# Compression in the scan stage as rounded passes, keys first, with the pages gathered by GpSimd's queue

## The diff under test

The products of the compression become rounded passes: each operand is split into a part rounded to the fp32r type (ScalarE) and the rest (VectorE), and three passes are summed, both heads side by side in the columns. Keys of all parts are done first, then values. 32 half units have 8 steps of three passes each, 400 columns wide for the parts with the prompt and 256 for the others. The 64 pages are gathered by GpSimd's DMA queue during the projection into a scratch in DRAM; the scan stage loads one part of keys or values at a time from it, into one raw buffer. Weights, pages and the key rows that come first are loaded from within the projection. Of the scan's buffers exp_acs and cb_masked are no longer doubled, and y_skip lies in seg.

```diff
...
+HALF_UNITS = 8 * 2 * N_PARTS // 2
+W_QUARTERS = 4
+QUARTER = PAIR_STEPS * P
+OVERRUN = 2
 SSD_CHUNKS = TOK_TILES
 UNITS_BEHIND = ((1, 0, 1),) + ((2, 1, 1),) * 7
 SAMPLE_UNITS = 2
-OUT_ROUNDS = ((0, POS_COLS, (DEC_BATCH,)), (0, POS_COLS + N_CHUNK, (0, 1)), (1, 0, (2, 3)), (2, 0, (4, 5)),
-              (3, 0, (6, 7)))
-OUT_AT = {10: 0, 13: 1, 18: 2, 26: 3}
-TAKE_AT = {11: 0, 14: 1, 20: 2, 28: 3}
+OUT_AT = {5: 0, 9: 1, 14: 2, 17: 3, 21: 4, 25: 5, 29: 6}
+TURN_AT = {11: 2, 13: 3}
+SECOND_OWN_AT = {11: 2, 12: 3}
...
+    def load(self, sp):
+
+        sp.dma_start(self.w_raw[:, 0], self.i["cmp_w1_0"][:, 0]).then_inc(self.w_landed[0], 16)
+        sp.wait_ge(self.pages_gathered[0], 16 * PART_PAGES)
+        sp.dma_start(self.raw[:].rearrange("p s j r n -> p (s j) (r n)"), self.gathered[0, 0]
+                     ).then_inc(self.pages_landed, 16)
+        sp.dma_start(self.w_raw[:, 1], self.i["cmp_w1_0"][:, 1]).then_inc(self.w_landed[1], 16)
+        sp.dma_start(self.rows[:], self.proj[KV_TILE0, :, 0:SEQ]).then_inc(self.rows_landed, 16)
...
-        grows = sb("exp_acs", [P, 2, H, P])
+        grow = sb("exp_acs", [P, H, P])
+        ends = sb("exp_end", [P, 2, H, 1])
         css = sb("c_scaled", [P, 2, H, P])
-        cbms = sb("cb_masked", [P, 2, 2, P])
-        xss = sb("x_scaled", [P, 2, INNER])
+        cbm = sb("cb_masked", [P, 2, P])
+        xss = early.x_scaled
...
+                def load_pages(m):
+                    kv, part = divmod(m, N_PARTS)
+                    sp.wait_ge(pages_split, 2 * m)
+                    if m < N_PARTS:
+                        sp.wait_ge(pages_gathered[part], 16 * PART_PAGES)
+                    sp.dma_start(raw[:].rearrange("p s j r n -> p (s j) (r n)"), gathered[kv, part]
+                                 ).then_inc(pages_landed, 16)
...
-                    b0 = PARTS[part][-2]
-                    for n in range(2 * PAGES):
-                        at = b0 * PAGES + n
-                        page = sp.value_load(table[0:1, at:at + 1], min_val=0, max_val=n_pool - 1)
-                        slot = ring0 + part % 2 * 2 * PAGES + n
-                        sp.dma_start(pages[:, slot].rearrange("p v r g n -> p (v r g n)"),
-                                     i["cmp_pages"][bass.ds(page, 1)].rearrange("o p c -> (o p) c")
-                                     ).then_inc(pages_landed[part], 16)
...
+                def half_unit(j):
+                    m, hh, later = j // 4, j // 2 % 2, j % 2
+                    w, bank, place, first = 2 * width(m), hp[j // 2 % 2], quarter(j) % W_QUARTERS, first_of(m)
+                    if j in TURN_AT:
+                        turn_rows(TURN_AT[j])
                     if j in OUT_AT:
                         outputs(OUT_AT[j])
-                    if j in (0, 4):
-                        pe.wait_ge(w_landed[kv], 32)
-                    if j >= 2:
-                        pe.wait_ge(hid_read, j - 1)
+                    pe.wait_ge(w_split, quarter(j) + 1)
+                    if j % 2 == 0 and j >= 4:
+                        pe.wait_ge(hid_read, j // 2 - 1)
                     if j == 0:
-                        pe.wait_ge(zeroed, 1)
-                        pe.wait_ge(pos_landed, 16)
-                    if j % PART_UNITS == 0:
-                        pe.wait_ge(pages_landed[part], 2 * PAGES * 16)
-                    pe.matmul(hp[j % 2][:, 0:1 + w], zeros[:, 0:P], zeros[:, 0:1 + w], start=True, stop=False)
-                    for k in range(2 * PAIR_STEPS):
-                        later, r = divmod(k, PAIR_STEPS)
-                        mm = pe.matmul(hp[j % 2][:, 1 - later:1 - later + w].rearrange("p (b n) -> p b n", n=PAGES),
-                                       w1s[:, kv, k, hh * P:(hh + 1) * P],
-                                       pages[:, pages_of(part), kv, r, g, :],
-                                       start=False, stop=k == 2 * PAIR_STEPS - 1)
-                    mm.then_inc(hid_ps, 1)
-
-                def outputs(n):
-
-                    part, first, seqs = OUT_ROUNDS[n]
-                    w, made = len(seqs) * N_CHUNK, hid_of(part)
-                    pe.wait_ge(hid_ready, (part + 1) * PART_UNITS)
-                    if n:
-                        pe.wait_ge(out_ready, n)
-                    for g in range(2):
-                        for hh in range(2):
-                            pe.matmul(op[g * HEAD_DIM:(g + 1) * HEAD_DIM, 0:w], w2s[:, 0, hh, :],
-                                      made[:, 0, hh, g, first:first + w], start=hh == 0, stop=hh == 1)
-                    for b in range(len(seqs)):
+                        pe.wait_ge(cleared, 4)
+                    if own(m) and j % 4 == 0:
+                        pe.wait_ge(own_ready, 2 + 2 * (m // N_PARTS))
+                        pe.wait_ge(pos_split, 1 + m // N_PARTS)
+                    if j % 4 == 0:
+                        pe.wait_ge(pages_split, 2 * m + 2)
+                    for r in range(PAIR_STEPS):
+                        c, k = slice(first + r * w + later, first + (r + 1) * w + later), slice(r * P, (r + 1) * P)
+                        mm = passes(pe, bank[:, 0:w], w_hi[:, place, k], w_lo[:, place, k], pages_hi[:, c], pages_lo[:, c],
+                                    later == 0 and r == 0, later == 1 and r == PAIR_STEPS - 1)
+                    if later:
+                        mm.then_inc(hid_ps, 1)
...
+                def round_weights(q):
+                    if q < 2:
+                        act.wait_ge(early.w_landed[q], 16)
+                    else:
+                        act.wait_ge(w_landed[q % W_QUARTERS], 16 * (q // W_QUARTERS + (q % W_QUARTERS >= 2)))
+                    act.activation(w_hi[:, q % W_QUARTERS], w_raw[:, q % W_QUARTERS], ACT.Copy).then_inc(w_hi_ready, 1)
+
+                def round_pages(m, s):
+                    if m == 0:
+                        act.wait_ge(early.pages_landed, 16)
+                    else:
+                        act.wait_ge(pages_landed, 16 * m)
+                    act.activation(seq_columns(pages_hi, m, s), raw[:, s], ACT.Copy).then_inc(pages_hi_ready, 1)
+
+                def round_own(n):
+                    act.wait_ge(shuffled, n + 1)
+                    act.activation(own_columns(pages_hi, n), turned_rows(n), ACT.Copy).then_inc(own_hi_ready, 1)
...
+                def rest_of_weights(q):
+                    place = q % W_QUARTERS
+                    dve.wait_ge(w_hi_ready, q + 1)
+                    dve.tensor_tensor(w_lo[:, place], w_raw[:, place], w_hi[:, place].bitcast(F32), ALU.subtract
+                                      ).then_inc(w_split, 1)
+
+                def rest_of_pages(m, s):
+                    dve.wait_ge(pages_hi_ready, 2 * m + s + 1)
+                    dve.tensor_tensor(seq_columns(pages_lo, m, s), raw[:, s], seq_columns(pages_hi, m, s).bitcast(F32),
+                                      ALU.subtract).then_inc(pages_split, 1)
+
+                def rest_of_own(n):
+                    dve.wait_ge(own_hi_ready, n + 1)
+                    dve.tensor_tensor(own_columns(pages_lo, n), turned_rows(n), own_columns(pages_hi, n).bitcast(F32),
+                                      ALU.subtract).then_inc(own_ready, 1)
...
+                    m = j // 4 + 1
+                    for s in range(2):
+                        if m < 2 * N_PARTS and j == max(4 * (m - 1) + s, 1):
+                            round_pages(m, s)
...
+                pool.wait_ge(table_landed, 16)
+                for at in range(DEC_BATCH * PAGES):
+                    part, slot = divmod(at, PART_PAGES)
+                    page = pool.value_load(table[0:1, at:at + 1], min_val=0, max_val=n_pool - 1)
+                    pool.dma_start(gathered[:, part, :, slot, :],
+                                   i["cmp_pages"][bass.ds(page, 1)].rearrange("o p (v c) -> (o v) p c", v=2)
+                                   ).then_inc(pages_gathered[part], 16)
...
```

More of the change, by code:

```diff
@@ L1183, in sample_unit, with __init__, scan_and_compress_stage @@
 def sample_unit(b):
-    first = UNITS - SAMPLE_UNITS
+    first = HALF_UNITS - SAMPLE_UNITS
     return range(first + b, first + b + 1) if b < SAMPLE_UNITS else range(0)
-def scan_and_compress_stage(core, i, o, nat, dt, dta, xc, y, proj, scratch, kc, vc, n_pool, v_stored):
+class EarlyLoads:
+    def __init__(self, nc, place, i, proj, gathered, pages_gathered):
+        self.i, self.proj, self.gathered, self.pages_gathered = i, proj, gathered, pages_gathered
+        self.place = place
+        at = lambda name, shape, offset, dt=F32: nc.alloc_sbuf_tensor_at(name, shape, dt, offset=place + offset)
+        weights, pages = [P, W_QUARTERS, QUARTER], 4 * 2 * PAGES * 2 * PAIR_STEPS * PAGES
+        self.w_raw = at("cmp_w_raw", weights, 0)
+        self.w_lo = at("cmp_w_lo", weights, 0, F32R)
+        self.raw = at("cmp_raw_pages", [P, 2, PAGES, 2 * PAIR_STEPS, PAGES], 4 * W_QUARTERS * QUARTER)
```

(174 more changed lines are left out.)

209 lines of the change are left out of this document (116 added, 93 removed).

## The computation

```python
CMP_BLOCK, CMP_STRIDE, CMP_HIDDEN, PAGE_SIZE, NSA_KV_HEADS, HEAD_DIM = 32, 16, 256, 128, 2, 64

def compress(rows, pe, w1, w2):
    bsz, L = rows.shape[:2]
    r = CMP_BLOCK // CMP_STRIDE
    nch = L // CMP_STRIDE
    n_cmp = nch - r + 1
    chunks = rows[:, :nch * CMP_STRIDE].reshape(bsz, nch, CMP_STRIDE, NSA_KV_HEADS, HEAD_DIM)
    pe_r = pe.reshape(r, CMP_STRIDE, HEAD_DIM)
    w1_r = w1.reshape(r, CMP_STRIDE, HEAD_DIM, CMP_HIDDEN)
    hid = jnp.einsum('bnsgd,sdh->bngh', chunks[:, :n_cmp] + pe_r[0][:, None, :], w1_r[0])
    for j in range(1, r):
        hid = hid + jnp.einsum('bnsgd,sdh->bngh', chunks[:, j:j + n_cmp] + pe_r[j][:, None, :], w1_r[j])
    return jax.nn.silu(hid) @ w2

# nsa_sample:
past_c = pool_c[page_table].reshape(bsz, PAST_LEN, 2, NSA_KV_HEADS, HEAD_DIM)
full_c = jnp.concatenate([past_c, kv_c], axis=1)
kc = compress(full_c[:, :, 0], pe_k, w1_k, w2_k)
vc = compress(full_c[:, :, 1], pe_v, w1_v, w2_v)
```

## The kernel as it stood

| | us |
|---|---|
| time, median of 3 runs | 2822.13 (2820.57 to 2825.39) |
| the profiled execution's own time | 2822.37 |
| its span | 2820.7 |
| TensorE matmuls busy (PE) | 2608.2 (92%) |
| VectorE busy (DVE) | 1584.8 (56%) |
| ScalarE busy (ACT) | 1002.4 (36%) |
| GpSimd busy (POOL) | 171.4 (6%) |
| scan and compression stage, by its first and last work in the trace | about 1099.7 to 1357 |

### One profiled run, no edit

One profiled execution on the slowest core, in us unless ns is written; L12 is line 12 of the kernel. 1 busy time (PEld: TensorE's weight loads), 2 busy tenths in 40 slices (PEclk: granted clock), 3 DMA queues, 4 the chain that ended last, 5 costly groups with the idle time before them and its releaser, 6 DMA issues. The chain is left out here.

```text
span 2820.7 us, 46467 instructions
## 1 busy us (share of the span) xinstructions
PE 2608.2 (92%) x18550; PEld 2450.9 (87%) x18550; DVE 1584.8 (56%) x2908; ACT 1002.4 (36%) x2107; POOL 171.4 (6%) x226
## 2 busy tenths in 40 slices
PE   6999999999979997999689996797779999999998
PEld 6999999999969996998566773696679999999997
DVE  7767667644264211343477762665586666666434
ACT  6333333411145222221366661343453333333112
POOL 0000000000100000110200004130200000000002
PEclk9999999999989998998599997798989999999999
DMA  3222222522035425120300005303012222233221
GB/s 99 81 81 70 81 81 69 201 77 78 1 127 108 58 85 177 37 94 5 104 24 23 8 1 196 123 12 107 16 43 83 75 74 82 76 132 116 78 77 64
DMA packets 121992, 220.24 MB, mean 78 GB/s; under 512 B 12834, under 2 KB 76754, under 8 KB 120242
## 3 DMA queue, kind: packets, MB, share of 16 engines
q1 hardware_dynamic: 115922, 201.51, 22.4%
q10 hardware_dynamic: 2880, 9.07, 0.8%
q0 software_dynamic: 2976, 6.68, 0.7%
HBM read 170.80 MB, written 48.24 MB: 78 GB/s over the span
## 5 line engine op out<-in xcount | busy, mean ns | idle before, releaser
L706 PE MATMUL ffn_gate_up<-ffn_h_hi,ffn_w 128*128 128x272 f32 x1912 | 558.5, 292 | 47.3 <-DVE ffn_w L865 33.9
L707 PE MATMUL ffn_gate_up<-ffn_h_lo,ffn_w 128*128 128x272 f32 x1912 | 556.7, 291 | 0.0
L708 PE MATMUL ffn_gate_up<-ffn_h_hi,ffn_w 128*128 128x272 f32 x1912 | 556.1, 291 | 0.0
L706 PEld LDWEIGHTS ffn_gate_up<-ffn_h_hi,ffn_w 128*128 128x128 f32 x1912 | 363.8, 190 | 51.3 <-DVE ffn_h_lo L860 20.1
L708 PEld LDWEIGHTS ffn_gate_up<-ffn_h_hi,ffn_w 128*128 128x128 f32 x1912 | 363.8, 190 | 0.0
L707 PEld LDWEIGHTS ffn_gate_up<-ffn_h_lo,ffn_w 128*128 128x128 f32 x1912 | 363.6, 190 | 0.0
L1068 DVE SCALAR_TENSOR_TENSOR x<-ffn_down,x 128x364 f32<-128x364 f32 (+1 forms) x240 | 125.8, 533 | 300.1 <-PE ffn_down L256 300.1
L865 DVE TENSOR_TENSOR ffn_w<-ffn_w_raw,ffn_w 128x512 fp32r<-128x512 f32 x264 | 181.0, 687 | 96.9 <-ACT ffn_w L560 96.7
L560 ACT ACTIVATE ffn_w<-ffn_w_raw 128x512 fp32r<-128x512 f32 x264 | 160.0, 624 | 91.2 <-PE ffn_down L708 78.3
L254 PE MATMUL mix_ps<-h_mix_hi,mix_w_hi 128*128 128x364 f32 x480 | 160.9, 335 | 18.4 <-DVE h_mix_lo L138 10.3
L706 PE MATMUL ffn_down<-ffn_h_hi,ffn_w 128*128 128x272 f32 x552 | 162.5, 294 | 7.5 <-DVE ffn_w L865 5.9
(11 more groups left out here) (532 smaller groups left out, 6163.1 us busy)
## 6 DMA issues: line engine op xcount, KB each, us to landing
ffn_w_raw<-in_w_ffn_in SPq DMA_DIRECT2D x88, 512.0 KB, 3.9
scratch_ffn_act<-ffn_prod SPq DMA_DIRECT2D x88, 272.0 KB, 2.5
ffn_h_raw<-scratch_ffn_act SPq DMA_DIRECT2D x44, 544.0 KB, 7.9
mix_w_lo<-in_w_mix SPq DMA_DIRECT2D x20, 512.0 KB, 3.8
ffn_h_raw<-in_w_ffn_out SPq DMA_DIRECT2D x16, 512.0 KB, 9.8
ssd_pages<-in_cmp_pages SPq DMA_DIRECT2D x64, 128.0 KB, 2.1
ffn_w_sum<-in_w_ffn_out SPq DMA_DIRECT2D x14, 512.0 KB, 11.0
scratch_x<-x SPq DMA_DIRECT2D x1, 4368.0 KB, 18.5
```

The lines of the kernel that those rows point to most:

```text
L706: pe.matmul(out, hi, x_hi, start=start, stop=False, skip_group_check=chained)
L707: pe.matmul(out, hi, x_lo, start=False, stop=False, skip_group_check=chained)
L708: mm = pe.matmul(out, lo, x_hi, start=False, stop=stop, skip_group_check=chained)
```

## A guess before measuring

The prediction took TensorE to bound the scan and compression stage. Products, stalls, start and gather summed as 50 - 8 + 6 - 1 = 47 us less, 2822 to 2775 us, range 2758 to 2792.

## Timing with the edit

Change in run time: -1.1%.

The changed kernel takes 2794.47 us, median of 4 runs (2789.28 to 2796.29), against 2822.89 us for the kernel before beside it: ratio 0.9894, 95% interval 0.9880 to 0.9907, 28.4 us less. The prediction said 2775 us, range 2758 to 2792. The direction held; the gain is six tenths of what was forecast, and the time lies outside the range.

What follows compares the result with a forecast made beforehand.

Steps and rivals of the forecast that it cites:

- What bounds the stage: Scan and compression stage, about 260 us: TensorE sets the time, busy without a gap from 1145 to 1310 us.
- The rival: Compression: splits, single raw page buffer and in-order waits outlast old products; half clock makes 97 us 194; near 2860 us; slower 0.02.
- The products: Compression on TensorE: 768 rounded passes take 97 us in place of 148 us, 50 us less.
- The 148: Compression before: plain fp32 products keep TensorE busy 140.3 us, products with zeros that open each unit 7.5 us.
- The 97: Compression after: 576 passes of 256 columns at 0.11 us, 64 us, plus 192 of 400 at 0.17 us, 33 us.
- Stalls of 8 us: Scan and compression stage: 8 us allowed for splitting work, the scan's single buffers and clock lost after them.
- The start: Start of the scan stage: two turns less and loads already issued, against the first splits, take 6 us off.
- The gather at 1 us: Projection stage: the gather by GpSimd runs under it, where TensorE is the bound, and costs 1 us.

## Review

### Why the prediction was right in direction and too large in size

The main cause of the 28 us is that the compression holds TensorE, which bounds the stage, for less time: 144.8 us before and 116.6 us after, 28.1 us less, both summed from start to start in the timeline. Of that, 10.6 us come from fewer, wider products that take both heads at once and need no opening product with zeros, and 17.5 us from rounded passes in place of plain fp32; with plain products of the new width these took 134.2 us and the kernel 2816.9 us, against 2794.5 us. That the whole kernel gained just as much as the products did is chance: an earlier start of the compression and a longer projection ahead of it nearly cancel.

**What bounds the stage: right.** The prediction took TensorE as the bound before and after. With plain products of the new width, and VectorE's and ScalarE's work unchanged, the scan's eight chunks took 165.7 us instead of 151.7. With some 27 us of the new splitting work left out, the stage took 223.0 us instead of 225.5. The rival, a chain over three engines that eats the gain and ends near 2860 us, fell with these two. What there is of such a chain is small: once, TensorE waited 1.95 us for the low part of the value weights and then ran eight steps of three passes in 6.04 us, where 4.47 us was measured with most page splits left out.

**The products, said to save 50 us: mis-sized, and the step that failed.** It set 148 us before against 97 us after, and the measured sums went from 144.8 to 116.6. These sums hold more than products at the full clock: one wait of TensorE in each (2.65 and 3.33 us), and what was lost at the 1.2 GHz level, 2.8 us before in one group of products (6.7 us where 3.9 is usual) and 5.1 us after in three (6.09 and 6.04 us where 4.5 to 4.6 is usual, 5.01 where 2.94 is usual). Without these the products went from 139 to 108 us: 31 us less, not 50. Two things went into the miss. The 148 added the busy times of two groups that overlap, the slow one among them, and is 9 us above the 139. The 97 is 11 us below the 108: it took the pass of 256 columns at 0.11 us, read from two neighbouring starts in the stage ahead, and 0.17 us for 400 columns; in this stage they take 0.12 and 0.18 to 0.19 us. Eight steps of three passes take 2.94 us at 256 columns, which comes 24 times, and about 4.56 us at 400, which comes 8 times: 24 x 2.94 + 8 x 4.56 = 107 us, and single groups took a little more. (Its own factors, 576 x 0.11 and 192 x 0.17, give 96 us.)

**Stalls of 8 us: right in size.** The rest of TensorE's time in the stage, scan products, output products and waits between the hidden products, grew from 75.5 to 80.5 us, 4.9 more before rounding. The waits and the lost clock inside the sums above come to 5.5 us before and 8.4 after, 3 more. That is 8 us together. Leaving most page splits out returned 2.5 us of the stage.

**The start, said to save 6 us: twice that.** From the first product of the stage to the first compression product it is 18.5 us where it was 30.6. With the first loads issued in the stage instead of ahead of it this was 24.6 us: half of the gain is the early issue; the other half, with two turned rows fewer and a new order of work, was not taken apart.

**The gather at 1 us: wrong.** The prediction held that the copies of pages by GpSimd's queue, running under a stage bound by TensorE, are nearly free. The projection stage lasted 8.9 us longer. 2.0 us of it came during the wide products, which is within what these differ by from one execution to the next, and 6.9 us in its last part, where ScalarE waited 6.5 us for one piece of weights that shares the DMA engines with the copies. With the gather left out the scan stage started 8.7 us earlier and the kernel took 2785.8 us. With the gather kept and the early loads moved into the scan stage, the wait stayed (7.5 us). With only 48 of the 64 pages copied, so that the last copy is issued at 1040 us, 5.5 of the 6.9 us came back and the kernel took 2787.7 us. TensorE bounds the projection only as long as each weight piece lands in time, and the last pieces have little slack. By the Trainium skill's page "DMA: Bandwidth & Descriptors", section "Queues, rings and completion order", each DMA engine takes turns between the queues that have work for it. The traces agree in so far as loads on another queue slow down: the median landing of the memory weights went from 5.2 to 10.9 us with the gather on its way, and was 5.7 us with the gather left out. The taking of turns itself no run here shows.

The clock matters in that last part too: TensorE did 0.54 us of work from 1092 to 1096 us and came back at a granted clock of 0.50 from 1096 to 1100 us, its 1.2 GHz level. By the Trainium skill's page "TensorE: Matmul & The Clock Gate", part 1, half rate is the default and activity lifts it; the row, half rate after near idleness, agrees.

In sum: the products gave 28.1 us, with their waits and lost clock, where 50 were said; TensorE's other time between them took 4.9 more; the stage's start and end gave 13.5 where 6 were said; and the stretch ahead of the stage took 9.7 where 1 was said. With 1.2 us gained behind the stage that is 28.1 - 4.9 + 13.5 - 9.7 + 1.2 = 28.2 us, the difference of the two profiled spans.

What stays open: why a pass of 256 columns takes 0.12 us here and 0.11 us in the projection's last part (the rate did not change with most page splits left out); and whether the copies hold the weights up at the DMA engines or at the memory, which no run separates.

### What to carry to other kernels

Price a product by the distance between starts over a whole unit at the stage where it will run, not by two neighbouring rows of another stage nor by added busy times, and price the units beside waits at the lower clock. A transfer put under a stage bound by TensorE is free only if no load of that stage has short slack: look at the wait for its last loads, and end the background copies ahead of them. Here the copies through DRAM cost 8.7 us of a change that gave 37 in its own stage.

### What the runs showed of the hardware that was not expected

GpSimd issued 64 copies of 128 KB in 222 us, 3.5 us each, with 1.07 us of its time per issue and pauses of up to 29 us, and a median of 8.4 us to landing. Three rounded passes of 256 columns (0.37 us) beat one plain fp32 product of that width (3.57 us for 8, 0.45 us) by only a fifth, and of the 28.1 us gained on TensorE 10.6 came from the wider shape. In the same stretch the early loads, which drove the DMA share to 1.0, hardly delayed weights issued a few us ahead of them (waits of 2.5 us against 1.9, median landing 5.7 us against 5.2), while the gather's copies did (6.5 us and 10.9 us).
